# Down projection of a Strassen-Winograd SwiGLU: one PSUM accumulation per product, fed from a ring of steps, with the block sums made during gate/up

### Which function is being tuned?

```python
D_FF = -(-8 * D_MODEL // (3 * 256)) * 256        # 2816
x = _layer_norm(alpha * x + g1 * mix, ln1_g, ln1_b)
u2 = _layer_norm(x) * (1 + sc2) + sh2
f = (jax.nn.silu(u2 @ w_gate) * (u2 @ w_up)) @ w_down
return _layer_norm(alpha * x + g2 * f, ln2_g, ln2_b)
```

### What was edited?

Down now goes product by product: for each of the seven products p, eleven steps of 128 contraction rows, all accumulated in PSUM. A step is one operand pair of 128x640 (hidden) and 128x512 (weight), loaded into a ring of twelve slots. Products that Winograd adds up (1, 6, 7, 4 and 5, 3) continue in the same banks, with a copy out between them. The block sums that this needs are made by GpSimd while gate/up runs, and stored in HBM: sums of hidden rows once per pair of blocks, sums of weight blocks in each block. Before gate/up, the sums of the input are stored once in fp32, for four of the five pairs of token tiles; those of the last pair are made in place in SBUF; the split comes after the load. The turn order of the first gate/up block changes, and the layer norm at the end takes its moments half row by half row.

```diff
-        k.sum_rows = parts("x_sums", [P, 4, NP, 512])
+        k.sum_rows = k.dram("x_sums_rows", [P, 4, NP - 1, 512])
+        k.hidden_sums = k.dram("hidden_sums_rows", [NF // 2, P, 4, HALF])
+        k.down_sums = k.dram("down_sums_rows", [NF // 2, P, 4, 512])
...
+        turns += [(p, g, s) for p, g in ps for s in range(2)]
...
     @block.gpsimd
     def _(pool):
+        def block_sums(f):
...
+            pool.wait_ge(dw_in, 32 * (f + 1))
+            b11, b12, b21, b22 = (dw[:, m, :] for m in range(4))
+            pool.tensor_tensor(b11, b12, b11, ALU.subtract).then_inc(dw_made, 1)
+            pool.tensor_tensor(b12, b22, b12, ALU.subtract).then_inc(dw_made, 1)
+            pool.wait_ge(dw_made, 4 * f + 2)
+            pool.tensor_tensor(b22, b22, b11, ALU.subtract).then_inc(dw_made, 1)
+            pool.wait_ge(dw_made, 4 * f + 3)
+            pool.tensor_tensor(b21, b21, b22, ALU.subtract).then_inc(dw_made, 1)
+            pool.wait_ge(dw_made, 4 * f + 4)
+            pool.dma_start(k.down_sums[f // 2].rearrange("p m (h x) -> p m h x", h=2)[:, :, f % 2, :], dw[:, :, :]).then_inc(dw_out, 16)
...
         for f in range(NF):
+            if f % 2:
+                third_sum(f // 2)
+            block_sums(f)
+            if f + 1 < NF:
+                k.w_sums(pool, f + 1)
+            if f % 2:
+                other_sums(f // 2)
...
-GROUPS = [(0, 1)] + [(f, 2) for f in range(2, NF, 4)]
-NG = len(GROUPS)
+NI = NF // 2
 D_ORDER = (2, 1, 6, 7, 4, 5, 3)
+STEPS = [(p, i) for p in D_ORDER for i in range(NI)]
+RING = 12
...
+    def step_high(act, n):
+        m = n % RING
+        act.wait_ge(k.step_in[m], 32 * (n // RING + 1))
+        act.activation(k.h_op[m][0][:, :], k.h_raw[m][:, :], ACT.Copy)
+        act.activation(k.d_op[m][0][:, :], k.d_raw[m][:, :], ACT.Copy).then_inc(k.step_hi, 1)
+
+    def step_low(dve, n):
+        m = n % RING
+        dve.wait_ge(k.step_hi, n + 1)
+        dve.tensor_tensor(k.h_op[m][1][:, :], k.h_raw[m][:, :], k.h_op[m][0][:, :], ALU.subtract)
+        dve.tensor_tensor(k.d_op[m][1][:, :], k.d_raw[m][:, :], k.d_op[m][0][:, :], ALU.subtract).then_inc(k.step_lo, 1)
...
-            for i in range(n):
-                mm = three(pe, bank_of(g, p, q), [x[:, i, q * P:(q + 1) * P] for x in d_op[p, 0]],
-                           [x[:, i, :] for x in d_op[p, 1]], i == 0 and p in (2, 1, 5), i == n - 1, p in (6, 7, 4, 3))
+        def unit(n, q):
+            p, i = STEPS[n]
+            pe.wait_ge(lo, n + 1)
+            if i == 0:
+                free(p, q)
+            m = n % RING
+            return three(pe, product_of(p, q), [x[:, q * P:(q + 1) * P] for x in h_op[m]], [x[:, :] for x in d_op[m]],
+                         i == 0 and p in (2, 1, 5), i == NI - 1, p in (6, 7, 4, 3))
+
+        for n in range(6 * NI):
+            for q in range(NP):
+                mm = unit(n, q)
...
+        for q in range(NP):
+            for n in range(6 * NI, 7 * NI):
+                mm = unit(n, q)
             mm.then_inc(prod, 1)
...
-        def add(g, p, q):
-            dve.wait_ge(prod, number[g, p, q])
-            taken(dve, before(g, p, q))
-            dve.tensor_tensor(block_of(p, q), bank_of(g, p, q), block_of(p, q), ALU.add).then_inc(by_vector, 1)
```

More of the change, by code:

```diff
@@ L1495, in _ @@
             pool.tensor_tensor(s4, a12, s2, ALU.subtract).then_inc(k.sums_made, 1)
[L1496 to L1500, removed]
+            pool.wait_ge(k.sums_made, 4 * q + 4)
+            pool.dma_start(k.sum_rows[:, :, q, :], made[:, :, :]).then_inc(k.sums_out, 16)
+        k.w_low(pool, 1, 0)
+        k.w_sums(pool, 0)
+        k.w_low(pool, 2, 0)
+        s1, s2, s3, s4 = (k.x_sum[f"s{m}"][:, NP - 1, :] for m in (1, 2, 3, 4))
+        pool.wait_ge(uf_ready, NT)
+        pool.tensor_tensor(s1, a21, a22, ALU.add).then_inc(k.last_sums, 1)
+        pool.wait_ge(k.last_sums, 1)
+        pool.tensor_tensor(s2, s1, a11, ALU.subtract).then_inc(k.last_sums, 1)
+        pool.wait_ge(k.last_sums, 2)
+        pool.wait_ge(u2_ready, NT)
+        pool.tensor_tensor(s4, a12, s2, ALU.subtract).then_inc(k.last_sums, 1)
+        for m in range(2):
+            pool.wait_ge(x1_out[m], 16 * (NT // 2))
+        pool.tensor_tensor(s3, a11, a21, ALU.subtract).then_inc(k.last_sums, 1)
     @block.sync
@@ new lines, in w_low, with w_sums @@
+    def w_low(eng, p, f):
+        eng.wait_ge(k.w_hi, w_split(f, p))
+        if f == 0 and p != 1:
+            eng.wait_ge(k.w_lo, w_split(f, p) - 1)
+        if p == 5:
+            eng.wait_ge(k.w_made, 4 * f + 2)
+        eng.tensor_tensor(w_op[p][1][:, :, :], source[p], w_op[p][0][:, :, :], ALU.subtract).then_inc(k.w_lo, 1)
+    def w_sums(pool, f):
+        made = k.w_made
+        pool.wait_ge(k.gu_in, 32 * (f + 1))
+        if f == 0:
+            pool.wait_ge(k.mix_ready, NT)
+        else:
+            pool.wait_ge(k.gu_prod, k.through(5, f - 1))
+        pool.tensor_tensor(w_t[5][:, :, :], b12, b11, ALU.subtract).then_inc(made, 1)
+        pool.wait_ge(made, 4 * f + 1)
+        if f >= 1:
+            pool.wait_ge(k.w_lo, w_split(f - 1, 6))
+        pool.tensor_tensor(w_t[6][:, :, :], b22, w_t[5][:, :, :], ALU.subtract).then_inc(made, 1)
+        pool.tensor_tensor(b12, b22, b12, ALU.subtract).then_inc(made, 1)
+        pool.wait_ge(made, 4 * f + 2)
+        if f >= 1:
+            pool.wait_ge(k.gu_prod, k.through(4, f - 1))
+        pool.tensor_tensor(w_t[4][:, :, :], b21, w_t[6][:, :, :], ALU.subtract).then_inc(made, 1)
@@ L1863, in load_raw, with load_blocks @@
                 sp.dma_start(raw[:, m, :, :], rows(k.i[name][0])[:, :, f * P:(f + 1) * P]).then_inc(k.gu_in, 16)
[L1865 to L1871, removed]
+        def load_blocks(f):
+            i, r = f // 2, f % 2
+            if f >= 1:
+                sp.wait_ge(dw_out, 16 * f)
+            for m in range(2):
+                sp.dma_start(dw[:, 2 * m:2 * m + 2, :], rows(k.i["w_down"][0])[:, 2 * i + m, :].rearrange("p (c h x) -> p c h x", c=2, h=2)[:, :, r, :]).then_inc(dw_in, 16)
@@ new lines, in third_sum @@
+        def third_sum(i):
+            a11, x = first[i % 2], first[(i + 1) % 2]
+            pool.wait_ge(h_even, 4 * i + 2)
+            pool.wait_ge(h_odd, 4 * i + 2)
+            if i >= 1:
+                pool.wait_ge(s_out["s2"], 16 * i)
+            else:
+                pool.wait_ge(k.x1_ready, NT)
+            pool.tensor_tensor(x[:, :], a11[:, :], a21[:, :], ALU.subtract).then_inc(h_made, 1)
+            pool.wait_ge(h_made, 4 * i + 1)
+            pool.dma_start(k.hidden_sums[i, :, 2, :], x[:, :]).then_inc(s_out["s3"], 16)
@@ L1953, in unit @@
             mm.then_inc(prod, 1)
[L1955 to L1974, removed]
+        for turn in k.turns:
+            unit(*turn)
+            if turn == (1, 0, 0):
+                k.late_u_t[0]()
+            if turn == (2, 0, 0):
+                k.late_u_t[1]()
@@ L2019, in silu_second @@
             act.activation(sg[:, cols(s)], out_of(4, f, s), ACT.Silu).then_inc(silu_odd, 1)
-        copy_p1(0, 0)
-        high(6, 0)
-        copy_p1(0, 1)
-        high(5, 0)
-        high(7, 0)
+        k.copy_p1(act, 0, 1)
+        k.s_high(act, 6, 1)
+        k.s_high(act, 5, 1)
+        for s in range(2):
+            copy_u2(0, s)
+        k.w_high(act, 7, 0)
+        k.s_high(act, 7, 0)
+        k.s_high(act, 7, 1)
         for f in range(NF):
             more = f + 1 < NF
-            high(4, f)
-            high(3, f)
+            k.w_high(act, 4, f)
+            k.w_high(act, 3, f)
+            if f == 0:
+                k.s_high(act, 3, 0)
+                k.s_high(act, 3, 1)
@@ L2030, in _ @@
             for s in range(2):
                 silu_first(f, s)
-            for s in range(2):
-                copy_u2(f, s)
-            if more:
-                high(1, f + 1)
-                high(2, f + 1)
-            for s in range(2):
-                copy_u3(f, s)
-            if more:
-                high(6, f + 1)
+            if f >= 1:
+                for s in range(2):
+                    copy_u2(f, s)
+            if f == 0:
+                for s in range(2):
+                    copy_u3(f, s)
+                k.w_high(act, 1, 1)
+                k.w_high(act, 2, 1)
+            else:
+                if more:
+                    k.w_high(act, 1, f + 1)
+                    k.w_high(act, 2, f + 1)
+                for s in range(2):
+                    copy_u3(f, s)
@@ L2041, in _ @@
+            if f == 0:
+                for s in range(2):
+                    silu_second(f, s)
+            if more:
+                k.w_high(act, 6, f + 1)
                 for s in range(2):
-                    copy_p1(f + 1, s)
-                high(5, f + 1)
-                high(7, f + 1)
-            else:
-                k.first_down_highs(act)
-            for s in range(2):
-                silu_second(f, s)
+                    k.copy_p1(act, f + 1, s)
+                k.w_high(act, 5, f + 1)
+                k.w_high(act, 7, f + 1)
+            else:
```

(208 more changed lines are left out.)

671 lines of the change are left out of this document (268 added, 403 removed).

### Where does the old version spend its time?

How to read it: one execution, slowest core, us unless ns; L and a number is a source line. 1 busy time by engine, 2 the same in 40 slices (tenths; PEclk the granted TensorE clock), 3 DMA queues, 4 the chain that set the end, 5 groups by cost and what they waited for, 6 DMA issues and landing times.

```text
span 1878.1 us, 24176 instructions
## 1 busy us (share of the span) xinstructions
PE 1651.9 (88%) x8925; PEld 1402.8 (75%) x8925; DVE 1209.0 (64%) x1633; ACT 857.9 (46%) x1400; POOL 513.0 (27%) x400
## 2 busy tenths in 40 slices
PE   5898965999999999899649999999999986999982
PEld 2898853656667777677539999999999974777762
DVE  3788775878778777588724443443334467787788
ACT  3566543767667677665323333333333343233222
POOL 1223343100212220025332112222222134444433
PEclk7999976999999999999869999999999997999996
DMA  9134467545635450453562222212222332112233
GB/s 360 51 119 115 116 169 200 165 135 164 169 82 142 107 124 31 149 176 136 202 224 74 74 73 74 65 60 67 69 71 74 101 116 90 42 71 101 102 126 142
DMA packets 148805, 221.98 MB, mean 118 GB/s; under 512 B 16697, under 2 KB 102457, under 8 KB 145617
## 3 DMA queue, kind: packets, MB, share of 16 engines
q1 hardware_dynamic: 131388, 147.59, 24.3%
q0 software_dynamic: 14960, 56.05, 10.6%
q10 hardware_dynamic: 2340, 16.80, 2.8%
HBM read 153.11 MB, written 67.21 MB: 117 GB/s over the span
## 4 chain that ended last, share of the span: by engine, by line
PE 56%; DVE 13%; issue 12%; DMA 6%; POOL 6%; ACT 5%; SPq 2%; DVEq 0%; POOLq 0%; ACTq 0%
PE pair L209 14%; PE pair L210 14%; PE pair L211 14%; PE pair L1210 3%; DMA down_raw_b<-in_w_down 3%; DVE sum_f L2448 2%; PE pair L1157 2%; PE pair L1156 2%; PE pair L1158 2%; DVE max_col L1350 2%; PE pair L1153 1%; PE pair L1154 1%; DVE sum_f L2457 1%; DVE down_lo L2204 1%; DMA gate_up_raw<-in_w_up 1%
## 5 line engine op out<-in xcount | busy, mean ns | idle before, releaser
L209 PE MATMUL pair<-x_s_hi,gate_up_hi 128*128 128x384 f32 (+1 forms) x704 | 218.1, 310 | 21.9 <-DVE gate_up_lo L2056 19.9
L211 PE MATMUL pair<-x_s_hi,gate_up_lo 128*128 128x384 f32 (+1 forms) x704 | 217.8, 309 | 0.0
L210 PE MATMUL pair<-x_s_lo,gate_up_hi 128*128 128x384 f32 (+1 forms) x704 | 217.7, 309 | 0.0
L209 PE MATMUL pair<-down_hi,hidden_hi 128*128 128x512 f32 x385 | 160.5, 417 | 58.5 <-DVE sum_f L2448 45.0
L1286 ACT ACTIVATE p_f<-pair 128x1024 f32<-128x1024 f32 (+1 forms) x144 | 140.7, 977 | 137.1 <-PE pair L1154 66.1
L1342 DVE TENSOR_TENSOR p_lo<-p_f,p_hi 128x1024 fp32r<-128x1024 f32 (+1 forms) x144 | 167.2, 1162 | 42.5 <-ACT p_hi L1290 42.1
L1350 DVE TENSOR_REDUCE max_col<-pair 128x1 f32<-128x1024 f32 x128 | 155.6, 1220 | 51.3 <-PE pair L1210 51.2
L210 PE MATMUL pair<-down_lo,hidden_hi 128*128 128x512 f32 x385 | 157.9, 410 | 0.0
L211 PE MATMUL pair<-down_hi,hidden_lo 128*128 128x512 f32 x385 | 157.3, 409 | 0.0
L209 PEld LDWEIGHTS pair<-x_s_hi,gate_up_hi 128*128 128x128 f32 x704 | 133.5, 190 | 23.0 <-DVE gate_up_lo L2056 20.1
L1290 ACT ACTIVATE p_hi<-p_f 128x1024 fp32r<-128x1024 f32 (+1 forms) x144 | 145.8, 1013 | 4.6
(11 more groups left out here) (295 smaller groups left out, 4152.3 us busy)
## 6 DMA issues: line engine op xcount, KB each, us to landing
w_ada_late<-in_w_ada ACTq DMA_DIRECT2D x16, 1024.0 KB, 5.3
hidden_rows<-product SPq DMA_DIRECT2D x44, 320.0 KB, 2.2
hidden_raw_a<-hidden_rows SPq DMA_DIRECT2D x20, 640.0 KB, 7.7
gate_up_raw<-in_w_gate SPq DMA_DIRECT2D x22, 512.0 KB, 4.0
gate_up_raw<-in_w_up SPq DMA_DIRECT2D x22, 512.0 KB, 5.3
down_raw_b<-in_w_down SPq DMA_DIRECT2D x20, 512.0 KB, 8.4
w_ada_first<-in_w_ada SPq DMA_DIRECT2D x8, 1024.0 KB, 14.0
o_tile<-o SPq DMA_DIRECT2D x10, 512.0 KB, 4.5
```

The source lines that it names most:

```text
L209: pe.matmul(out, a[0], b[0], start=start, stop=False, skip_group_check=onto)
L210: pe.matmul(out, a[0], b[1], start=False, stop=False, skip_group_check=onto)
L211: return pe.matmul(out, a[1], b[0], start=False, stop=stop, skip_group_check=onto)
```

### What were the times without the change?

| | |
|---|---|
| time, median of 3 | 1878.27 us (1877.97 to 1879.81) |
| the profiled execution | 1879.92 us, span 1878.1 us |
| granted TensorE clock, mean | 0.941 of full speed |
| TensorE busy | 1651.9 us, 88% of the span |
| VectorE / ScalarE / GpSimd busy | 64% / 46% / 27% |
| DMA | 221.98 MB, mean 118 GB/s |
| gate/up stage | from about 945 to 1508 us |
| down stage | from about 1508 us to the end |

### Faster or slower?

The edit saved 5.1% of the run time.

The kernel takes 1782.34 us (1781.41 to 1784.75, 4 runs) where it took 1879.04 us (1877.97 to 1880.19, 4 runs) on the same chip: a ratio of 0.9487, 95% interval 0.9471 to 0.9504. That is 96.7 us less. The forecast was 1783 us.

A forecast was written before the change was run, and what follows sets the result against it. In down, vector work and pauses between groups set the pace, not TensorE; TensorE bounds gate/up. From 1878 us, 80 for down and 15 for the start of gate/up were subtracted, giving 1783 us, range 1765 to 1812.

The forecast's parts named there:

- the largest term, down: Down stage: accumulating eleven steps in a bank and moving block sums out gives 290 us for 370, a gain of 80 us.
- the start of gate/up: Start of gate/up: TensorE waits 30.0 us for weight low parts; input block-sum loads shrink to 40%, gaining 15 us.
- TensorE waits 45.0 us for vector additions: Down stage before: TensorE waits 45.0 us for additions emptying its banks; 190 additions, 122.9 us of VectorE, shrink to some 20.
- vector work and pauses between groups: Down stage before: these, not TensorE, set the pace of its 370 us.
- The rate of TensorE: Down products: 0.227 us per matmul at full granted clock, so all 1155 need about 262 us.
- the 4 us to the first step: Start of the down stage: 4 us estimated before its first step, part of the 290 us.
- the 8 us for joints and clock: Down stage: 8 us estimated for joints and clock beside the 262 us of products.
- The tail: End of the down stage: 16 us estimated, part of the 290 us.
- The ring: Down operand loads: each step brings 576 KB, about 173 GB/s, and the ring is expected to keep up.
- the 2 us of the estimate: Down stage: VectorE and ScalarE need under 2 us a step, where TensorE needs 3.4 us.
- That TensorE should not see the block sums added to gate/up: Gate/up: added sums go to GpSimd and DMA queues; TensorE, busy 20.00 of 20.00 us, should not see them.
- The prediction's strongest way to slower: Gate/up: GpSimd sums and stores hold back each block 5 us, 110 us in all, about 1893 us; chance of slower 0.03.

### Why was the prediction right, and what in it was wrong?

The forecast of 1783 us was met (1782.34), by a sum in which three terms were off and cancelled: down gained 90.2 us and not 80, the start of gate/up 27.1 us and not 15, and the rest of gate/up lost 19.4 us where nothing was put down. The mechanism of the largest term, down, was right; that the sum came out within 1 us is luck.

**The main cause.** The change took 90.2 us out of the down stage (371.9 to 281.7 us), because TensorE no longer waits in it: 58.5 us of waits before, none after, and the clock went up with that. Before, each group of the contraction had a chain (load, GpSimd's block sums, ScalarE's split, VectorE's split), and VectorE's one queue also had to empty every bank into SBUF. In the kernel before, with the block sums left out, the whole took 46.4 us less; with the additions cut to 8 columns, 24.0 us less; with both, 64.9 us less (one run each, beside seven of the kernel before between 1873.47 and 1879.99 us). Of the block sums' share, 13 to 16 us are GpSimd's work beside VectorE's, measured by keeping GpSimd busy on data that nobody needs, and the rest, 31 to 33 us, are splits waiting for sums. The moved block sums are thus worth more than the accumulation in PSUM, as far as narrow additions can stand for none (each still took 158 ns, so the share of the additions is a lower bound), though the waits of the profile named the additions. The two together account for 66.3 of the 90.2 us. The other 23.9 us lie in the first matmuls of the stage, in its last group, whose products and layer norm were interleaved, and in the tail; which part of the new order gives them was not tried alone.

**"TensorE waits 45.0 us for vector additions" was read too literally.** The prediction gave 45.0 us of TensorE's waits to VectorE's additions and 12.3 us to low parts of the operands. The numbers are the profile's, but the names are not the causes. With additions of 0.16 us instead of 0.68 the waits put down to them were still 30.2 us; with full additions and no block sums they were 20.9 us. An addition whose product is ready stands in VectorE's queue behind a split whose block sum is not: in the kernel with narrow additions, the longest wait put down to one (8.6 us) ended behind two splits of block sums of 2.32 and 3.89 us, the first of which had itself waited for ScalarE and GpSimd. The prediction's words for the stage, "vector work and pauses between groups", hold; the order of size that its two numbers suggest is reversed.

**The rate of TensorE was right.** The prediction put down 262 us for the products, at the 0.227 us per matmul read from a stretch of the kernel before in which TensorE had almost no pause. It held for the whole stage: 1155 matmuls from the first start to the last in 261.6 us, at a granted clock of 1.00. Two terms beside it were too large: of the 4 us to the first step and the 8 us for joints and clock nothing is visible (the first down matmul starts 0.12 us after the last of gate/up, and no two starts in the stage are more than 0.24 us apart). The low clock of the stage before went with the pauses: from the first to the last matmul it was 0.91 before, 0.98 with both causes left out, and 1.00 after the change. The tail was put at 16 us and took 20.1.

**The ring is fed.** A step needs 576 KB in 3.4 us, 173 GB/s by the estimate; 201 GB/s were moved on average during the products (other loads included), at a DMA share of 0.61, and TensorE never stopped for a load. VectorE's splits took 1.7 us a step (896 and 780 ns), ScalarE's 1.4 (741 and 620 ns), under the 2 us of the estimate.

**The start of gate/up gained 27.1 us, not 15.** The prediction took 17.64 of 30.0 us of waits for a weight load queued behind the loads of the input's block sums. The 17.64 us are the time of the load and not of the pause. The 30.0 us are two pauses of 19.9 and 10.0 us with different causes, and the load ends only the second. With half the number and half the bytes of those loads in the kernel before, that load landed in 10.79 us instead of 17.64, the second pause fell from 10.0 to 4.0 us, and the kernel was 11.1 us faster (one run against one); the first pause stayed at 19.9 us. What ends the first is read from the two traces and was not tried alone. In the kernel before, GpSimd finishes the last input sums, waits for their high part, subtracts for 4.57 us, and makes the first weight sums of gate/up only then:

```profile
943.70 0.72 POOL L1497 DMA_DIRECT2D x_sums_hi_rows<-x_sums_high  x1 [2.24 <-ACT x_sums_high L1662]
944.37 4.57 POOL L1498 TENSOR_TENSOR x_sums<-x_sums,x_sums_high 128x2048 fp32r<-128x2048 f32 x1
949.23 0.72 POOL L1500 DMA_DIRECT2D x_sums_lo_rows<-x_sums  x1 [0.30 <-POOL x_sums L1498]
949.90 1.34 POOL L1904 TENSOR_TENSOR gate_up_t<-gate_up_raw 128x512 f32<-128x512 f32 x1
```

In the kernel after they are made at 913.87 us, in a gap before the last input sums:

```profile
913.87 1.36 POOL L1884 TENSOR_TENSOR gate_up_t<-gate_up_raw 128x512 f32<-128x512 f32 x1
915.30 1.62 POOL L1888 TENSOR_TENSOR gate_up_t<-gate_up_raw,gate_up_t 128x512 f32<-128x512 f32 x1
```

A third pause lies before these two, and the prediction did not count it. TensorE's waits from 880 to 1060 us hold, in the kernel before,

```profile
PE pair L209 <- DVE gate_up_lo L1772: 10.7, 1, 10.7
```

a low part of the first weights that VectorE made only behind the layer norm. The change gives it to GpSimd (that line of the diff is not shown above), and in the kernel after TensorE waits for it

```profile
PE pair L212 <- POOL gate_up_lo L1875: 4.0, 2, 2.2
```

Between 905 and 990 us the pauses of TensorE longer than 0.8 us add up to 42.2 us before and 16.5 us after, which is 25.7 of the 27.1 us. How they divide among the edits made there (the input's sums stored once and split after the load, the low parts of the first weights on GpSimd, its new order, the turns of the first block) no run shows.

**That TensorE should not see the block sums added to gate/up was wrong.** TensorE lost 19.4 us over 21 blocks. The step that failed concluded, from the sums going to GpSimd and the DMA queues while TensorE was busy 20.00 of 20.00 us, that they cost no time. GpSimd had the time (87.90 us busy of 420 us), but its queue also makes the weight sums that TensorE needs next. The added sums wait for a load, and the urgent weight sums waited behind them. With the two jobs swapped and nothing else changed, the kernel took 1767.36 us and the 21 blocks 518.6 us, 2.2 us above the kernel before: the order cost 17.3 of the 19.4 us. The prediction's strongest way to slower, GpSimd's sums and stores holding back each block by 5 us, had this mechanism; its real price was under 1 us a block.

**VectorE and GpSimd.** The Trainium skill, "SBUF — State Buffer", section "SBUF: two separate sides", says that the two engines arbitrate for a shared pair of ports as an exclusive lock, and that VectorE needs it when it has two SBUF inputs, against a GpSimd operation that reads SBUF. The runs agree in kind: VectorE's splits (two SBUF inputs, 128x1280) took 1482 ns with the block sums left out and GpSimd idle, and in the kernel before 1757 ns on average where they split block sums, part of them while GpSimd made the next ones, and 1483 ns where they split loaded blocks; VectorE's additions (one input in PSUM, 128x512) took 683 and 681 ns. Slower splits did not decide the loss in gate/up: with the two jobs swapped, the two groups of splits there went from 952 and 1332 ns to 1503 and 747 ns, together 6.5 us longer, and the kernel got faster.

### What carries over to other kernels?

A wait that the profile puts down to a short instruction may belong to the one in front of it in the same queue: look at what that engine was idle for before adding up the short ones. An engine with free time has room for more work only if that work does not hold up what others need next from its queue; put what others need first, and what waits for a load behind it. A stretch in which the bounding engine has no pause gives the rate to forecast with; the mean rate of a stage contains its pauses and the clock that they cost.

### What did the runs show of the hardware that was not expected?

- Cutting a VectorE addition of PSUM and SBUF from 512 to 8 columns brought it from 681 to 158 ns and not near zero: by this pair of sizes, 190 of them still cost 30 us of VectorE.
- TensorE held a granted clock of 1.00 for 262 us of matmuls without a pause, with 16 DMA engines busy to 0.61 on average beside it.
- A stage can lose 19.4 us and still look full: from 1060 to 1480 us TensorE was busy for 410.53 of 420 us after the change and for 420.00 before, and no pause that the profile names was longer than 2.5 us. The count of matmuls in equal stretches (2781 and 2870) showed the loss at once.
